# The last four units of the output projection multiplied block by block, and the final norm taken per block on VectorE

## The chip, the cores and the metric

The kernel runs on the 8 cores of one Trainium2 chip. Every core runs the same program on its own slice of the work and exchanges nothing with the others. The metric is device time in microseconds (us) of the slowest core; less is better. The engines of a core are called by the profile's names: PE (TensorE, matrix products), PEld (its weight load), DVE (VectorE), ACT (ScalarE), POOL (GpSimd), SP (SyncE, which here issues every DMA).

## The reference

One decoder layer on `x` (2048 tokens by 1024), then a final RMSNorm. The stretch that the change touches is the end:

```python
merged = jax.nn.sigmoid(ga) * y_a + jax.nn.sigmoid(gb) * y_b
x = x + gate[:, None, :] * (merged @ w_out[l])
return rms_norm(x, g_final)      # x * rsqrt(mean(x*x) + 1e-6) * g_final
```

Ahead of it stand an adaptive RMSNorm of `x`, one wide input projection, a sliding-window attention (branch A), a forgetting attention over all earlier tokens (branch B), and their projections `y_a` and `y_b`.

## The kernel before, in words

Each core owns two blocks of 128 tokens (block 0 is block c, block 1 is block c + 8). Keys and values of all tokens are computed in a first stage; the second stage (queries, gates, attention, projections) is for the two own blocks alone.

**The order by hand.** `second_stage()` returns one list of steps, `order`. Every engine's program walks the same list and emits its own part of each step, so the list sets the order of each engine's queue. Engines wait for one another by semaphores alone.

**Weights in parts.** Matrix products run in a reduced fp32 format, so a number is split in a rounded part (`hi`) and a rest (`lo`), and each product is three matmuls, hi x hi, hi x lo, lo x hi (`three`, L884 to L886). Weights come in units of 128 rows by 1024 columns, 512 KB. `load_unit` fetches one into `raw`, a ring of `RAW = 3` homes; a home may be filled again when the unit that was in it has been split. The step `split` turns a unit into its parts: ACT rounds it (`hi_unit`, L1220, 128x1024), then DVE subtracts the left half and POOL the right half (`lo_unit`, L578, 128x512 each). A split unit lies in one of four homes, two of `wd_hi`/`wd_lo` and two in the tile `h_own`, which is free by then; a unit is split only when the products of the unit four places earlier are done (`unit_done`).

**The end.** Units `U_OA..` and `U_OB..` (four each) are the branches' projections, `U_OUT..U_OUT+7` the output projection. The merged activations are transposed (`turn_m`) into `mT_hi`, `mT_lo`. `out` multiplies output unit `kt` with block `b`: two halves of 512 columns, three matmuls each. Each of the four (block, half) pairs has its own PSUM bank and sums over the eight units. Before, units 0 to 5 were taken with block 0 and block 1 in turn, and units 6 and 7 with block 0 first and then with block 1. Then come:

- `residual`: DVE multiplies the products by the gate row (L1802, reads PSUM) and adds `x` (L1803, reads SBUF twice) to give `res`, in one part of 1024 columns for block 0 and two of 512 for block 1; ACT squares each part with a running sum (L1438); POOL multiplies `res` by the final gain `g_final` into `scaled`, which lies in the tile `gates` (L815): all of block 0 and the right half of block 1;
- `roots`: DVE takes the left half of block 1 times the gain (L1808), then both blocks' sums together through mean plus epsilon (L1810, L1813), reciprocal (L1455), ACT's square root (L1441), three steps that refine it (L1457 to L1459) and the scale (L1815);
- `normalize`: ACT scales block 0 (L1446) and DVE block 1 (L1821); SP stores each block (512 KB, L751) and waits for both stores.

Of the kernel before, what the change touches and what calls it, by code (L numbers as in the profile page):

```python
# [71 lines left out]
U_LATE = U_OB + 2  # L72
RAW = 3
# [45 lines left out]
def second_stage():  # L119
# [115 lines left out]
    window_products(1)  # L235
    turn(last, 4)
    window_products(2)
    turn(last, 5)
# [3 lines left out]
    order.append(("split", U_OB + 2))  # L242
    order.extend([("y", 1, 0, 0), ("y", 1, 0, 1), ("gate_heads", last // 2), ("split", U_OB + 3)])
    order.extend([("y", 1, 1, 0), ("y", 1, 1, 1), ("split", U_OUT)])
# [14 lines left out]
def build(nc, I, out):  # L259
# [25 lines left out]
    raw_units = [u for u in range(UNITS) if u not in LATE_WV]  # L285
# [19 lines left out]
    def sem(name):  # L305
        return stack.enter_context(nc.semaphore(name))

    with ExitStack() as stack:
# [115 lines left out]
        raw_loaded = [sem(f"raw_loaded{i}") for i in range(RAW)]  # L424
        late_loaded = [sem(f"late_value_unit_loaded{i}") for i in range(2)]
# [85 lines left out]
        gain_by_vector = sem("final_gain_applied_by_vector")  # L511
        gain_by_pool = sem("final_gain_applied_by_pool")
# [85 lines left out]
        def wait_raw(eng, u):  # L598
            if u in LATE_WV:
                eng.wait_ge(late_loaded[u - LATE_WV[0]], 16)  # L600
            else:
                eng.wait_ge(raw_loaded[raw_no[u] % RAW], 16 * (raw_no[u] // RAW + 1))

# [11 lines left out]
        with nc.Block() as block:  # L615

            @block.sync
            def _(sp):
# [92 lines left out]
                for step, *what in order:  # L711
                    if step == "split" and what[0] not in LATE_FETCH or step == "fetch":

                        if what[0] + RAW < UNITS:
                            load_unit(what[0] + RAW)
# [13 lines left out]
                    elif step == "load_v":  # L729
                        load_v(what[0])  # L730
                    elif step == "load_gates":
# [15 lines left out]
                    elif step == "normalize":  # L747

                        for b in (1, 0):
                            sp.wait_ge(out_ready[b], 1)  # L750
                            sp.dma_start(out[b], scaled[:, b, :]).then_inc(out_stored, 16)  # L751
                sp.wait_ge(out_stored, 32)
# [3 lines left out]
            def _(gp):  # L756
# [47 lines left out]
                for step, *what in order:  # L804
# [4 lines left out]
                    elif step == "residual":  # L809

                        b = what[0]
                        cols = slice(0, D) if b == 0 else slice(CH, D)
                        gp.wait_ge(last_loaded, 32)
                        gp.wait_ge(res_ready, 1 if b == 0 else 3)
                        nc.gpsimd.tensor_tensor(scaled[:, b, cols], res[:, b, cols], gf_row[:, cols], ALU.mult).then_inc(gain_by_pool, 1)  # L815
# [65 lines left out]
            def _(pe):  # L881
# [148 lines left out]
                for at, (step, *what) in enumerate(order):  # L1030
# [163 lines left out]
                    elif step == "out":  # L1194
                        k, b = what
                        u = U_OUT + k
                        blk = slice(b * P, (b + 1) * P)
                        if b == 0:
                            wait_lo(pe, u)
                            pe.wait_ge(m_lo_ready, k // 2 + 1)  # L1200
                        if k == 0 and b == 0:

                            pe.wait_ge(turn_free, len(turn_no))
                            pe.wait_ge(value_free, 2 * NH)
                        for half in range(2):
                            cols = slice(half * CH, (half + 1) * CH)
                            last = three(ps[:, TURN + 2 * b + half, :], mT_hi[:, k, blk], mT_lo[:, k, blk],
                                         wd_of(0, u)[:, cols], wd_of(1, u)[:, cols], k == 0, k == KT - 1)
                            if k == KT - 1:
                                last.then_inc(out_half_done, 1)  # L1210
                        if b and k < KT - 1:
                            last.then_inc(unit_done, 1)
# [3 lines left out]
            def _(act):  # L1216
# [103 lines left out]
                for step, *what in order:  # L1320
# [113 lines left out]
                    elif step == "residual":  # L1434
                        b = what[0]
                        for n, cols in enumerate(RESIDUAL_PARTS[b]):
                            act.wait_ge(res_ready, b + n + 1)
                            nc.scalar.activation(m_tok[:, b, cols], res[:, b, cols], ACT.Square, accum_out=squared[:, b + n:b + n + 1]).then_inc(summed, 1)  # L1438
                    elif step == "roots":
                        act.wait_ge(fin_inv, 1)  # L1440
                        nc.scalar.activation(fin[:, 3, :], fin[:, 2, :], ACT.Sqrt).then_inc(fin_root, 1)  # L1441
                    elif step == "normalize":

                        act.wait_ge(fin_ready, 1)
                        act.wait_ge(gain_by_pool, 1)
                        nc.scalar.activation(scaled[:, 0, :], scaled[:, 0, :], ACT.Copy, scale=fin[:, 5, 0:1]).then_inc(out_ready[0], 1)  # L1446
# [3 lines left out]
            def _(dv):  # L1450
# [172 lines left out]
                for step, *what in order:  # L1623
# [170 lines left out]
                    elif step == "residual":  # L1794

                        b = what[0]
# [3 lines left out]
                        for n, cols in enumerate(RESIDUAL_PARTS[b]):  # L1800
                            dv.wait_ge(out_half_done, 2 + b + n if b else 2)
                            step_(nc.vector.tensor_tensor(res[:, b, cols], out_products[:, cols], c_row[:, cols], ALU.mult))  # L1802
                            nc.vector.tensor_tensor(res[:, b, cols], res[:, b, cols], x_own[:, b, cols], ALU.add).then_inc(res_ready, 1)  # L1803
                    elif step == "roots":
                        f = [fin[:, i, :] for i in range(6)]

                        dv.wait_ge(res_ready, 2)
                        nc.vector.tensor_tensor(scaled[:, 1, 0:CH], res[:, 1, 0:CH], gf_row[:, 0:CH], ALU.mult).then_inc(gain_by_vector, 1)  # L1808
                        dv.wait_ge(summed, 2)
                        step_(nc.vector.tensor_scalar(f[1], squared[:, 0:2], 1.0 / D, EPS, ALU.mult, ALU.add))  # L1810

                        dv.wait_ge(summed, 3)
                        step_(nc.vector.scalar_tensor_tensor(f[1][:, 1:2], squared[:, 2:3], 1.0 / D, f[1][:, 1:2], ALU.mult, ALU.add))  # L1813
                        inverse_root(f[1], f[2], f[3], f[4], fin_inv, fin_root, 1)
                        nc.vector.tensor_tensor(f[5], f[3], f[4], ALU.mult).then_inc(fin_ready, 1)  # L1815
                    elif step == "normalize":

                        dv.wait_ge(fin_ready, 1)
                        dv.wait_ge(gain_by_vector, 1)
                        dv.wait_ge(gain_by_pool, 2)  # L1820
# [64 lines left out]
```

## Time and profile before

| | us |
|---|---|
| median of 3 runs | 517.89 (517.2 to 518.49) |
| the profiled execution, device time | 516.8 |
| its span on the slowest core, core 7 | 515.0 |
| spans of the 8 cores | 509.2 to 515.0 |
| busy on core 7: PE / DVE / ACT / POOL | 451.5 / 353.5 / 244.6 / 188.4 |

The span runs from a core's first to its last instruction; the device time of the same execution is 1.8 us more, and the median of the runs is another 1.1 us more. All positions below are microseconds from the start of core 7's span. A timeline shows each instruction with its start, its length and, in brackets, the idle time of its engine before it and what ended that. PE is busy for 88% of the span, but not at the end: its last matmul starts at 502.05.

### The profile page before, as it was taken

Reading aid. Unit: us, or ns where it says so; the run is one execution under the profiler, and the core shown is the slowest. Engines: PE = TensorE matmul, PEld = TensorE weight load, DVE = VectorE, ACT = ScalarE, POOL = GpSimd, SP = SyncE. Lnnn points to the kernel's source line nnn. Section 1 sums busy time; section 2 is a strip of 40 time slices with the busy share of each in tenths; the row PEclk is TensorE's granted clock in tenths of the full one; section 3 lists DMA queues with packets and bytes.
Section 4 is the critical chain, followed back from the end, with each engine's and each line's share of the span. In section 5 each row is a group of like instructions: output and inputs, shape, how many; then the busy total and the mean of one; then the engine's idle time right before and its main releaser. Section 6 shows DMA issues by size and latency. Waiting matters only on the chain.

```text
span 515.0 us, 7565 instructions; the slowest of 8 cores (509.2 to 515.0 us)
## 1 busy us (share of the span) xinstructions
PE 451.5 (88%) x2630; PEld 380.9 (74%) x2630; DVE 353.5 (69%) x680; ACT 244.6 (47%) x461; POOL 188.4 (37%) x206
## 2 busy tenths in 40 slices
PE   2155689999999999999979999999998999999990
PEld 0144688999898989899957887777766777788770
DVE  1899587646877677683587644655678998747736
ACT  2321534422332425142463556655578877873613
POOL 3133351101011111104054763667644544257543
PEclk9977799999999999999999999999999999999997
DMA  7995538564456564633454453568865667724812
GB/s 207 316 309 195 209 57 271 118 223 112 130 183 185 166 190 139 186 93 98 114 197 136 153 171 129 154 192 269 254 240 192 220 232 248 260 81 137 299 56 81
DMA packets 47759, 92.72 MB, mean 180 GB/s; under 512 B 5141, under 2 KB 32213, under 8 KB 44374
## 3 DMA queue, kind: packets, MB, share of 16 engines
q1 hardware_dynamic: 47722, 92.24, 56.4%
q8 instruction: 21, 0.34, 0.3%
q14 instruction: 16, 0.13, 0.1%
HBM read 72.15 MB, written 20.07 MB: 179 GB/s over the span
## 4 chain that ended last, share of the span: by engine, by line
PE 61%; DVE 19%; DMA 6%; ACT 5%; issue 5%; POOL 1%; SPq 1%; DVEq 0%; ACTq 0%; POOLq 0%
PE ps L884 14%; PE ps L886 13%; PE ps L885 13%; PE ps L911 7%; PE ps L912 3%; DMA xt<-in_x_t 3%; DVE part_max L1715 3%; DVE acc L1467 3%; DMA raw<-in_w_values 3%; PE ps L1132 2%; DVE h_own L1724 2%; DVE ada_w L1515 2%; PE ps L1153 2%; ACT h_own L1409 1%; DVE h_own L1492 1%
## 5 line engine op out<-in xcount | busy, mean ns | idle before, releaser
L578 POOL TENSOR_TENSOR wd_lo<-raw,wd_hi 128x512 fp32r<-128x512 f32 (+1 forms) x44 | 72.7, 1652 | 73.4 <-ACT wd_hi L1220 72.5
L911 PE MATMUL ps<-h_ring,wk_hi 128*128 128x512 f32 x224 | 79.4, 397 | 2.2 <-DVE k_sum L1500 2.2
L803 POOL TENSOR_TENSOR k_lo<-k_sum,k_hi 128x256 fp32r<-128x256 f32 x32 | 23.4, 737 | 143.7 <-ACT k_hi L1255 143.6
L578 DVE TENSOR_TENSOR wd_lo<-raw,wd_hi 128x512 fp32r<-128x512 f32 x42 | 32.9, 786 | 48.5 <-ACT wd_hi L1220 48.3
L1220 ACT ACTIVATE wd_hi<-raw 128x1024 fp32r<-128x1024 f32 x44 | 46.3, 1058 | 40.7 <-PE ps L886 37.1
L884 PE MATMUL ps<-wv_hi,h_ring 128*128 128x264 f32 (+1 forms) x224 | 63.8, 285 | 0.0
L885 PE MATMUL ps<-wv_lo,h_ring 128*128 128x264 f32 (+1 forms) x224 | 63.3, 282 | 0.0
L886 PE MATMUL ps<-wv_hi,h_ring 128*128 128x264 f32 (+1 forms) x224 | 63.2, 282 | 0.0
L912 PE MATMUL ps<-h_ring,wk_lo 128*128 128x256 f32 x224 | 62.7, 280 | 0.0
L884 PE MATMUL ps<-wd_hi,h_own 128*128 128x512 f32 (+1 forms) x144 | 58.2, 404 | 3.0 <-DVE wd_lo L578 3.0
L885 PE MATMUL ps<-wd_lo,h_own 128*128 128x512 f32 (+1 forms) x144 | 55.5, 386 | 0.0
L1255 ACT ACTIVATE k_hi<-k_sum 128x256 fp32r<-128x256 f32 x32 | 13.4, 419 | 88.5 <-DVE k_sum L1500 46.7
L886 PE MATMUL ps<-wd_hi,h_own 128*128 128x512 f32 (+1 forms) x144 | 55.4, 385 | 0.0
L911 PEld LDWEIGHTS ps<-h_ring,wk_hi 128*128 128x128 f32 x224 | 42.0, 187 | 11.8 <-DVE k_sum L1500 2.5
L912 PEld LDWEIGHTS ps<-h_ring,wk_lo 128*128 128x128 f32 x224 | 42.3, 189 | 0.0
L884 PEld LDWEIGHTS ps<-wv_hi,h_ring 128*128 128x128 f32 x224 | 42.2, 189 | 0.0
L885 PEld LDWEIGHTS ps<-wv_lo,h_ring 128*128 128x128 f32 x224 | 42.2, 188 | 0.0
L886 PEld LDWEIGHTS ps<-wv_hi,h_ring 128*128 128x128 f32 x224 | 42.1, 188 | 0.0
L1500 DVE TENSOR_REDUCE k_sum<-ps 128x256 f32<-128x512 f32 x32 | 21.5, 687 | 29.9 <-PE ps L912 29.1
L1724 DVE TENSOR_TENSOR h_own<-ps,h_own 128x512 fp32r<-128x512 f32 x48 | 32.7, 686 | 9.4 <-ACT h_own L1409 9.3
L1132 PE MATMUL ps<-ident,p 128*128 128x128 f32 x224 | 33.8, 273 | 2.8 <-DVE h_own L1724 2.1
L1399 ACT ACTIVATE p<-ps,neg_m 128x512 f32<-128x512 f32 x48 | 33.0, 695 | 6.4 <-DVE neg_m L1719 6.1
(247 smaller groups left out, 1087.5 us busy)
## 6 DMA issues: line engine op xcount, KB each, us to landing
raw<-in_w_units SPq DMA_DIRECT2D x62, 512.0 KB, 4.5
ada_w<-in_ada_t SPq DMA_DIRECT2D x8, 1025.0 KB, 13.9
xt<-in_x_t SPq DMA_DIRECT2D x8, 1024.0 KB, 8.2
v_parts<-v_st SPq DMA_DIRECT2D x16, 512.0 KB, 3.7
kA<-k_parts SPq DMA_DIRECT2D x8, 1024.0 KB
v<-v_parts SPq DMA_DIRECT2D x8, 1024.0 KB, 6.5
k_parts<-k_hi SPq DMA_DIRECT2D x64, 64.0 KB, 2.3
k_parts<-k_lo SPq DMA_DIRECT2D x64, 64.0 KB, 2.2
```

The source lines that it names most:

```text
L578: engine.tensor_tensor(lo[:, cols], raw_of(u)[:, cols], f32(hi[:, cols]), ALU.subtract).then_inc(done, 1)
L803: gp.tensor_tensor(k_lo[:, idx % 2, :], k_sum[:, idx % 2, :], f32(k_hi[:, idx % 2, :]), ALU.subtract).then_inc(k_lo_ready, 1)
L884: nc.tensor.matmul(o, hi, w_hi, start=begin, stop=False)
L885: nc.tensor.matmul(o, hi, w_lo, start=False, stop=False)
L886: return nc.tensor.matmul(o, lo, w_hi, start=False, stop=end)
L911: nc.tensor.matmul(o, wk_hi[:, k, cols], h[:, k, :], start=(k == 0), stop=False)
L912: return nc.tensor.matmul(o[:, 0:PT_], wk_lo[:, k, cols], h[:, k, 0:PT_], start=False, stop=(k == KT - 1))
L1132: last = nc.tensor.transpose(ps[:, turn_bank[key], s * P:(s + 1) * P], p[:, i % 2, a:a + P], ident[:])
L1220: nc.scalar.activation(unit_parts(u)[0], raw_of(u), ACT.Copy).then_inc(unit_hi, 1)
L1399: nc.scalar.activation(p[:, r, c * CH:(c + 1) * CH], ps[:, score_bank[no], :], ACT.Exp, bias=neg_m[:, r, blk:blk + 1], accum_out=den[:, i ...
L1500: nc.vector.tensor_reduce(k_sum[:, idx % 2, :], src, AX.X, ALU.add).then_inc(k_summed, 1)
L1724: nc.vector.tensor_tensor(pt_of(n)[:, :, 1, :], ps[:, turn_bank[key], :].rearrange("p (s t) -> p s t", s=4), f32(pt_of(n)[:, :, 0, :]), AL ...
```

## The change

It has three parts.

1. The last four output units are multiplied block by block: units 4 to 7 with block 0 (both halves), then units 4 to 7 with the left half of block 1, then with its right half. All four must be split before the first pass reaches them, so the last two splits move ahead of these products. An `out` step is now one half.
2. The final norm is taken per block, all of its wide work but the squares on DVE. `residual`, `roots` and `normalize` become steps of a block or a part, in the order residual of block 0, residual of block 1's left half, roots of block 0, residual of block 1's right half, normalize block 0, roots of block 1, normalize block 1. One DVE instruction (`scalar_tensor_tensor`) multiplies `res` by the scale and by the gain; POOL's and ACT's multiplications fall away. Block 0 is stored whole, block 1 in two halves.
3. Output units 0 to 5 get raw homes of their own, in tiles free by then: two in `res`, four in `p`. Their loads (step `load_out`) wait for no ring home, only (from the third on) for the end of the attention. Units 6 and 7 still use the ring.

```diff
+OWN_RAW = range(U_OUT, U_OUT + 6)
...
     window_products(1)
+    order.append(("load_out", 0))
     turn(last, 4)
     window_products(2)
+    order.append(("load_out", 1))
...
-    for kt in range(KT - 2):
-        order.extend([("out", kt, 0), ("out", kt, 1)] + [("split", U_OUT + kt + 2)])
+    for kt in range(KT // 2):
+        order.extend([("out", kt, 0, 0), ("out", kt, 0, 1), ("out", kt, 1, 0), ("out", kt, 1, 1), ("split", U_OUT + kt + 2)])
         if kt == 1:
             order.extend([("turn_m", 2), ("turn_m", 3)])
-
-    order.extend([("out", kt, b) for b in range(2) for kt in range(KT - 2, KT)])
-    order.extend([("residual", 0), ("residual", 1), ("roots",), ("normalize",)])
+    order.extend([("split", U_OUT + 6), ("split", U_OUT + 7)])
+
+    order.extend([("out", kt, 0, half) for kt in range(KT // 2, KT) for half in range(2)])
+    order.extend([("out", kt, 1, half) for half in range(2) for kt in range(KT // 2, KT)])
+    order.extend([("residual", 0, 0), ("residual", 1, 0), ("roots", 0), ("residual", 1, 1), ("normalize", 0), ("roots", 1), ("normalize", 1)])
...
+            if u in OWN_RAW:
+
+                k = u - U_OUT
+                if k < 2:
+                    return res[:, k, :]
+                return p[:, 1, (k - 2) * D:(k - 1) * D] if k < 5 else p[:, 0, 2 * D:3 * D]
...
+                    elif step == "load_out":
+                        k = what[0]
+
+                        if k >= 2:
+                            sp.wait_ge(used_p, len(value_no))
+                        sp.dma_start(raw_of(U_OUT + k), I["w_units"][U_OUT + k - len(WV)]).then_inc(out_unit_loaded[k], 16)
...
-                        gp.wait_ge(res_ready, 1 if b == 0 else 3)
-                        nc.gpsimd.tensor_tensor(scaled[:, b, cols], res[:, b, cols], gf_row[:, cols], ALU.mult).then_inc(gain_by_pool, 1)
...
-                        nc.scalar.activation(scaled[:, 0, :], scaled[:, 0, :], ACT.Copy, scale=fin[:, 5, 0:1]).then_inc(out_ready[0], 1)
+                        act.wait_ge(fin_inv, b + 1)
+                        nc.scalar.activation(fin[:, 3, b:b + 1], fin[:, 2, b:b + 1], ACT.Sqrt).then_inc(fin_root, 1)
...
-                        nc.vector.tensor_scalar(scaled[:, 1, :], scaled[:, 1, :], fin[:, 5, 1:2], None, ALU.mult).then_inc(out_ready[1], 1)
+                        b = what[0]
+                        if b == 0:
+
+                            dv.wait_ge(summed, 2)
+                            step_(nc.vector.tensor_scalar(fin[:, 1, 1:2], squared[:, 1:2], 1.0 / D, EPS, ALU.mult, ALU.add))
+                        dv.wait_ge(fin_ready, b + 1)
+                        for cols in RESIDUAL_PARTS[b]:
+                            nc.vector.scalar_tensor_tensor(scaled[:, b, cols], res[:, b, cols], fin[:, 5, b:b + 1], gf_row[:, cols],
+                                                           ALU.mult, ALU.mult).then_inc(out_ready[b], 1)
```

What stands in a row on DVE at the end of the program, before (`res` is the residual sum, `fin` the small per-token numbers, `gates` the output tile):

```order
L1802 TENSOR_TENSOR res<-ps,c_row 128x512
L1803 TENSOR_TENSOR res<-res,x_own 128x512
L1802 TENSOR_TENSOR res<-ps,c_row 128x512
L1803 TENSOR_TENSOR res<-res,x_own 128x512
L1808 TENSOR_TENSOR gates<-res,gf_row 128x512
L1810 TENSOR_SCALAR fin<-squared 128x2
...
L1815 TENSOR_TENSOR fin<-fin 128x2
L1821 TENSOR_SCALAR gates<-gates,fin 128x1024
```

and on the same engine now, from block 1's left half on:

```order
L1807 TENSOR_TENSOR res<-ps,c_row 128x512
L1808 TENSOR_TENSOR res<-res,x_own 128x512
L1815 TENSOR_SCALAR fin<-squared 128x1
L1460 RECIPROCAL fin<-fin 128x1
...
L1807 TENSOR_TENSOR res<-ps,c_row 128x512
L1808 TENSOR_TENSOR res<-res,x_own 128x512
L1826 TENSOR_SCALAR fin<-squared 128x1
L1829 SCALAR_TENSOR_TENSOR gates<-res,fin,gf_row 128x1024
...
L1829 SCALAR_TENSOR_TENSOR gates<-res,fin,gf_row 128x512 x2
```

Block 0's scale moved between block 1's two halves, its output behind the second, and the small steps run twice.

SP's queue from the fox projection's loads on, before:

```order
L631 DMA raw<-in_w_units 128x1024 x9
L745 DMA x_own<-in_x_own 128x2x1024
L746 DMA gf_row<-in_g_final 128x1024
L631 DMA raw<-in_w_units 128x1024 x4
L751 DMA out<-gates 128x1024 x2
```

and now:

```order
L643 DMA raw<-in_w_units 128x1024 x4
L748 DMA res<-in_w_units 128x1024
L643 DMA raw<-in_w_units 128x1024
L748 DMA res<-in_w_units 128x1024
L643 DMA raw<-in_w_units 128x1024 x2
L748 DMA p<-in_w_units 128x1024 x4
L763 DMA x_own<-in_x_own 128x2x1024
L764 DMA gf_row<-in_g_final 128x1024
L769 DMA out<-gates 128x1024
L769 DMA out<-gates 128x512 x2
```

The four loads that stood behind `x_own` and `gf_row` are ahead of them, six of them into homes of their own, and the second store is cut in two.

## Rows read from the trace of the kernel before

**Rows 1.** The page's first line: the slowest core's span, all cores' range.

```profile
span 515.0 us, 7565 instructions; the slowest of 8 cores (509.2 to 515.0 us)
```

**Rows 2.** Busy us by stretch: PE, PEld, DVE, ACT, POOL, clock, DMA, GB/s.

```profile
502.30:510.60 8.30, 0.15 (x1) 0.00 (x0) 7.74 (x13) 3.55 (x8) 3.92 (x2) 0.82 0.00 0
```

**Rows 3.** Timeline of PE: start us, us, engine line op out<-in shapes, count.

```profile
472.38 0.39 PE L884 MATMUL ps<-h_own,az_hi 128*128 128x512 f32 x1
...
491.09 0.39 PE L884 MATMUL ps<-wd_hi,mT_hi 128*128 128x512 f32 x1
...
499.25 0.40 PE L886 MATMUL ps<-h_own,mT_lo 128*128 128x512 f32 x1
...
502.05 0.40 PE L886 MATMUL ps<-h_own,mT_lo 128*128 128x512 f32 x1
```

**Rows 4.** Timeline of DVE, ACT and POOL behind the last products, some rows.

```profile
499.75 1.22 DVE L1802 TENSOR_TENSOR res<-ps,c_row 128x1024 f32<-128x1024 f32 x1 [5.10 <-PE ps L886]
...
502.27 1.06 ACT L1438 ACTIVATE p<-res 128x1024 f32<-128x1024 f32 x1 [8.35 <-DVE res L1803]
502.41 2.34 POOL L815 TENSOR_TENSOR gates<-res,gf_row 128x1024 f32<-128x1024 f32 x1 [6.60 <-DVE res L1803]
502.87 2.42 DVE L1803 TENSOR_TENSOR res<-res,x_own 128x512 f32<-128x512 f32 x1
...
505.22 0.68 DVE L1802 TENSOR_TENSOR res<-ps,c_row 128x512 f32<-128x512 f32 x1
...
505.93 0.69 DVE L1803 TENSOR_TENSOR res<-res,x_own 128x512 f32<-128x512 f32 x1
...
506.66 0.63 ACT L1438 ACTIVATE p<-res 128x512 f32<-128x512 f32 x1 [0.60 <-DVE res L1803]
506.77 1.58 POOL L815 TENSOR_TENSOR gates<-res,gf_row 128x512 f32<-128x512 f32 x1 [2.02 <-DVE res L1803]
507.14 1.23 DVE L1810 TENSOR_SCALAR fin<-squared 128x2 f32<-128x2 f32 x1
507.19 0.19 ACT L1438 ACTIVATION_READ_ACCUMULATOR p<-res 128x1 f32 x1
508.41 0.16 DVE L1813 SCALAR_TENSOR_TENSOR fin<-squared,fin 128x1 f32<-128x1 f32 x1
...
508.80 0.20 ACT L1441 ACTIVATE fin<-fin 128x2 f32<-128x2 f32 x1 [1.42 <-DVE fin L1455]
...
509.83 1.15 ACT L1446 ACTIVATE gates<-gates,fin 128x1024 f32<-128x1024 f32 x1 [0.82 <-DVE fin L1815]
509.83 0.75 DVE L1821 TENSOR_SCALAR gates<-gates,fin 128x1024 f32<-128x1024 f32 x1
```

**Rows 5.** Groups by line and shape: busy us, mean ns of one.

```profile
L1515 DVE SCALAR_TENSOR_TENSOR raw<-raw,c_row 128x1024 f32<-128x1024 f32 x8 | 9.7, 1215 | 0.0
```

**Rows 6.** DMA issues: KB each, median us from issue to landing.

```profile
k_parts<-k_hi SPq DMA_DIRECT2D x64, 64.0 KB, 2.3
...
out<-gates SPq DMA_DIRECT2D x2, 512.0 KB, 3.1
```

**Rows 7.** Timeline of the splits of late units on ACT, DVE and POOL.

```profile
481.99 3.49 POOL L578 TENSOR_TENSOR h_own<-raw,h_own 128x512 fp32r<-128x512 f32 x2 [0.72 <-ACT h_own L1220]
...
484.27 1.76 DVE L578 TENSOR_TENSOR h_own<-raw,h_own 128x512 fp32r<-128x512 f32 x1
...
487.32 0.69 DVE L578 TENSOR_TENSOR wd_lo<-raw,wd_hi 128x512 fp32r<-128x512 f32 x1
...
487.43 1.75 POOL L578 TENSOR_TENSOR wd_lo<-raw,wd_hi 128x512 fp32r<-128x512 f32 x1 [1.95 <-ACT wd_hi L1220]
...
492.86 1.06 ACT L1220 ACTIVATE h_own<-raw 128x1024 fp32r<-128x1024 f32 x1 [1.17 <-DMA raw<-in_w_units]
```

**Rows 8.** Timeline: ACT rounds the last unit of branch B's projection.

```profile
467.20 1.06 ACT L1220 ACTIVATE h_own<-raw 128x1024 fp32r<-128x1024 f32 x1 [0.68 <-DMA raw<-in_w_units]
```

**Rows 9.** The line that loads units, behind 440 us: issue to landing.

```profile
DMA to landing us min/median/max: 3.2/4.5/9.2
```

More of the change, by code:

```diff
@@ L284, in build @@
     LATE_WV = WV[2:]
-    raw_units = [u for u in range(UNITS) if u not in LATE_WV]
+    raw_units = [u for u in range(UNITS) if u not in LATE_WV and u not in OWN_RAW]
     raw_no = {u: n for n, u in enumerate(raw_units)}
@@ L424, in build @@
         raw_loaded = [sem(f"raw_loaded{i}") for i in range(RAW)]
+        out_unit_loaded = [sem(f"out_unit_loaded{i}") for i in range(len(OWN_RAW))]
         late_loaded = [sem(f"late_value_unit_loaded{i}") for i in range(2)]
@@ L712, in _ @@
                     if step == "split" and what[0] not in LATE_FETCH or step == "fetch":
[L714 to L715 removed]
+                        if what[0] not in OWN_RAW and raw_no[what[0]] + RAW < len(raw_units):
+                            load_unit(raw_units[raw_no[what[0]] + RAW])
                     elif step == "forget_rows":
@@ L1194, in _ @@
                     elif step == "out":
-                        k, b = what
+                        k, b, half = what
                         u = U_OUT + k
-                        blk = slice(b * P, (b + 1) * P)
-                        if b == 0:
+                        blk, cols = slice(b * P, (b + 1) * P), slice(half * CH, (half + 1) * CH)
+                        if b == 0 and half == 0:
                             wait_lo(pe, u)
                             pe.wait_ge(m_lo_ready, k // 2 + 1)
[L1201 to L1211, printed above, removed]
+                            if k == 0:
+                                pe.wait_ge(turn_free, len(turn_no))
+                                pe.wait_ge(value_free, 2 * NH)
+                        last = three(ps[:, TURN + 2 * b + half, :], mT_hi[:, k, blk], mT_lo[:, k, blk],
+                                     wd_of(0, u)[:, cols], wd_of(1, u)[:, cols], k == 0, k == KT - 1)
+                        if k == KT - 1:
+                            last.then_inc(out_half_done, 1)
+                        elif k < KT // 2 and b and half:
                             last.then_inc(unit_done, 1)
@@ L1799, in _ @@
                             dv.wait_ge(last_loaded, 32)
[L1800 to L1803, printed above, removed]
+                        dv.wait_ge(out_half_done, 3 + n if b else 2)
@@ L1804, in _ @@
+                        step_(nc.vector.tensor_tensor(res[:, b, cols], out_products[:, cols], c_row[:, cols], ALU.mult))
+                        nc.vector.tensor_tensor(res[:, b, cols], res[:, b, cols], x_own[:, b, cols], ALU.add).then_inc(res_ready, 1)
                     elif step == "roots":
-                        f = [fin[:, i, :] for i in range(6)]
-                        dv.wait_ge(res_ready, 2)
-                        nc.vector.tensor_tensor(scaled[:, 1, 0:CH], res[:, 1, 0:CH], gf_row[:, 0:CH], ALU.mult).then_inc(gain_by_vector, 1)
@@ L1809, in _ @@
[L1809 to L1814, printed above, removed]
+                        b = what[0]
+                        f = [fin[:, i, b:b + 1] for i in range(6)]
```

50 lines of the change are left out of this document (24 added, 26 removed).

## The prediction, made before the changed kernel was run

> **What bounds the kernel now.** I read the spans first, then the busy time by stretch, then the timeline of the end, and last the rows of the splits, because the change asks more of them. The slowest core's span is 515.0 us [rows 1], in an execution of 516.8, so 1.8 lie around the span; the median of the runs, 517.89, is 1.1 above this execution. I take differences from the trace and put them on the median.
>
> PE is dense through the output projection. From the first matmul of output unit 4 (491.09) to the last of all (502.05) lie 47 steps [rows 3], 10.96 / 47 = 0.233 us each, with no gap. Then comes an end of 515.0 - 502.05 = 12.95 us in which PE does nothing and DVE is the bound: busy 7.74 of 8.30 us [rows 2]. That end has three parts: DVE's chain from 499.75 to 509.83, ACT's scaling to 510.98, and 4.02 us from there to the span's end for the stores [rows 1, 4].
>
> Within the chain two rows are out of scale. The addition of `x` on 512 columns takes 0.69 us at 505.93 and 2.42 at 502.87, and a two-column instruction takes 1.23 at 507.14 where the like one at 508.41 takes 0.16 [rows 4]. Beside each of the long ones POOL runs its multiplication by the gain (2.34 from 502.41, 1.58 from 506.77) [rows 4]. So POOL's help costs DVE 1.73 + 1.07 = 2.8 us on the path. The Trainium skill, SBUF — State Buffer, section "SBUF: two separate sides", calls the port pair that the two engines share an exclusive lock that the loser waits for whole; by that rule these two rows are waits, and the trace agrees with its 2.42 against 0.69.
>
> **Part 2, the norm per block on DVE, with part 1's earlier block 0.** When can DVE start? Before, the last matmul for block 0 started at 499.25 and DVE at 499.75 [rows 3, 4], so 0.50 from the start of a last matmul. With the new order 24 matmuls stand behind block 0's last and 12 behind that of block 1's left half: 24 x 0.233 = 5.6, so block 0 is ready at 502.05 - 5.6 + 0.50 = 496.95, the left half at 502.05 - 2.8 + 0.50 = 499.75, the right half at 502.55, if PE ends when it did.
>
> Pitches, from [rows 4] where POOL doesn't stand beside: from block 0's first multiplication to its square 502.27 - 499.75 = 2.52; for a half, multiplication to addition 505.93 - 505.22 = 0.71, one more 512-column step (507.14 - 505.93) / 2 = 0.60, first multiplication to square 506.66 - 505.22 = 1.44; a square of 512 with its sum 507.19 + 0.19 - 506.66 = 0.72; the small steps 508.41 to 509.83 = 1.42, of which 0.39 lie ahead of the square root and 1.03 from its start. The fused instruction does not stand in this end; the same form on 1024 columns takes 1.215 [rows 5]. I use that, and 0.60 per 512. Walked through:
>
> Residual of block 0: 496.95, its square starts at 499.47, all beside products. Residual of the left half: 499.75 to 499.75 + 1.31 = 501.06; its square runs 501.19 to 501.91 on ACT. Roots of block 0: DVE is ready for the root at 501.06 + 0.39 = 501.45, but ACT's queue has that square ahead of it until 501.91, so the root starts at 501.93 and DVE is through at 502.96. What is queued behind it is the residual of the right half, ready at 502.55: it starts 0.4 late, 502.96 to 504.27. Normalize block 0: one small step (0.20) and 1.215, to 505.7; the last square ended at 504.40 + 0.72 = 505.1, hidden. Roots of block 1: 1.42, to 507.1. Normalize block 1: 0.60 + 0.68, to 508.4. Before, the last compute ended at 510.98. Saved: 2.6 us.
>
> Cross-check: before, 8.4 us lay between the right half's readiness (502.55) and the last compute, 2.8 of them lock time, so 5.6 without; now it is 5.85. The computing side gains by the lock, then, and by nothing else: the residual of block 0 goes under products (2.4 less behind them), but DVE gets block 0's output (1.2), the slower form of block 1's (1.215 for 0.75 [rows 4, 5]) and a second round of small steps (1.2 to 1.4).
>
> **The stores.** Before, two stores of 512 KB were issued back to back and landed in 3.1 [rows 6]. Now block 0's leaves at 505.7 and is in flight during the roots; the last one is 256 KB. No row shows a 256 KB store to `out`; 64 KB stores took 2.3 and 512 KB 3.1 [rows 6]. Bounds: 0 to 0.8 saved. I take 2.5, so 0.6, as the engines are otherwise idle. The Trainium skill, DMA: Bandwidth & Descriptors, section on the anatomy of one DMA, fits 2.0 us fixed plus bytes over 436 GB/s, for another way of issuing; an estimate by it is 2.6, so the saving would be 0.5 and the sum 0.1 less.
>
> **Part 1, what the four units need.** PE reaches unit 7 after three units of six matmuls: 491.09 + 18 x 0.233 = 495.29. Before, it had taken 12 per unit until there. Each split costs DVE's and POOL's halves, and these two exclude each other too: the pair of unit 4 ran from 487.32 to 487.43 + 1.75 = 489.18, 1.86 us; two units in a row ran from 481.99 to 484.27 + 1.76 = 486.03, 4.04 for two [rows 7]. Units 5, 6 and 7 are now wanted in a row. ACT rounds them at about 487.3, 488.4 and 491.1 (unit 7 is free to go when unit 3's products end at 491.09), each ahead of the pair that waits. So the pairs run back to back: 489.18 + 3 x 2.02 = 495.2, against 495.29 wanted. That is a margin of 0.1. With 1.86 a pair the margin is 0.5; with 0.3 more a pair PE stalls 0.8. I take 0.1 of stall and keep 0 to 0.8.
>
> **Part 3, the raw homes.** Before, ACT waited 1.17 for unit 7's raw until 492.86 [rows 7]; its POOL half would then end near 495.8, 0.5 after PE wants it. The own homes take that wait away, so they pay for part 1 and for nothing else: PE had no gap there [rows 3]. Cost: the same bytes, five more DMA issues in SP's queue. Six loads move ahead of `x_own` and `gf_row`; these are wanted at 496.95 only, behind nearly all of the products. Two of the loads now stand between those of branch B's last units. The unit at 467.20 was waited for (0.68) by ACT, but PE wanted its product at 472.38 [rows 3, 8]: 467.20 + 1.06 + 0.69 = 469.0, a lead of 3.4. I cost it at nothing.
>
> **Sum.** 2.6 + 0.6 - 0.1 = 3.1. Span 515.0 - 3.1 = 511.9, this execution 513.7, median 517.9 - 3.1 = **514.8**. Bounds of the unknown terms: 2.6 + 0 - 0.8 = 1.8 and 2.6 + 0.8 + 0 = 3.4, so 514.5 to 516.1, and about 0.6 on either side for how the median itself scatters. A measurement of this kernel tells 0.3%, 1.55 us, from no change, so "faster" is below 516.3.
>
> **Rivals.**
> A, slower: the lock on the last four units. If no DVE half fits beside another, each pair costs POOL's 1.75 and DVE's 1.76 in full [rows 7], 3.5 a unit; four end at 487.32 + 14.0 = 501.3, PE stalls 6.0, and the time is 514.7 + 6.0 = 520.7. It turns slower from 3.2 us a unit. For it: DVE's 1.76 rows exist. Against: such a row contains POOL's time, and the two in a row took 2.02 each. 0.05. A weaker form, 2.3 to 2.7 a unit, stalls 1.2 to 2.8 and gives 515.9 to 517.5: 0.06, most of it no change.
> B, no change: the early loads share the DMA engines with branch B's last unit. Landings here went from 3.2 to 9.2 [rows 9]; 6.0 late less the 3.4 of lead stalls PE 2.6: 517.4. Against: SP issues them behind that stage's own. 0.06.
> C, no change: the fused instruction with a pointer and two SBUF inputs costs double, 2.4 more in all, time 517.2. Against: 1.215 in eight like rows. 0.03.
> D, more gained: on other cores or executions PE does wait for late raw weights, and the homes end that. The median's 1.1 over this execution bounds it: 513.7. Against: nothing in core 7's rows. 0.08.
>
> **Numbers.** Forecast 0.72, A 0.11, B 0.06, C 0.03, D 0.08. Faster by over 0.3%: 0.72 + 0.08 + 0.02 of A = 0.82; within: 0.04 + 0.06 + 0.03 = 0.13; slower: 0.05. The range, 513.4 to 516.7, holds the forecast with scatter and D and the mild part of A.
>
> **What would show it.** In the changed profile: the 512-column additions all near 0.69 and no two-column step above 0.2; the square root of block 0 held by the left half's square; DVE's last output ending 6.4 us behind the start of PE's last matmul, where ACT's ended 8.9 behind it before; the last store landing in about 2.5; PE without a gap at unit 7's first matmul. It is wrong if PE's last matmul moves later by over half a microsecond, or if the residual of block 0 doesn't start under the products.

## The result and the profile after

| | before | after |
|---|---|---|
| median of 6 runs, us | 517.81 (517.09 to 518.53) | 512.68 (512.34 to 515.6) |
| ratio, 95% interval | | 0.9905 (0.9886 to 0.9924) |
| profiled execution, us | 516.8 | 513.19 |
| its span on the slowest core | 515.0 (core 7) | 511.5 (core 1) |
| PE's last matmul starts at | 502.05 | 502.86 |
| from that start to the end of the last compute | 8.93 | 6.10 |
| from the end of the last compute to the span's end | 4.02 | 2.54 |

Faster, as forecast, by 4.9 us (3.9 to 5.9) where 3.1 were predicted. The median lies 0.7 below the range's low end. The profiled pair alone differs less (3.6 us), since the slowest core of the profiled execution after reached its last matmul 0.8 later than that of before. Here and in the experiments, executions in which one die ran at a lower granted clock are left out of the ratios.

"The end" is from here on what lies between the start of PE's last matmul and the end of a core's span. It is the same on all cores: 12.9 to 13.1 us before, 8.5 to 8.9 after. The slowest core's end went from 12.95 to 8.64, so 4.3 shorter, where the prediction's two terms make 3.2 (2.6 and 0.6).

The timeline of DVE and ACT behind block 0's last product, of the changed kernel (start us, us, engine line op tiles shapes, idle before), to be held against [rows 4]:

```profile
497.76 1.23 DVE L1807 TENSOR_TENSOR res<-ps,c_row 128x1024 f32<-128x1024 f32 x1 [3.82 <-PE ps L897]
...
501.21 0.69 DVE L1808 TENSOR_TENSOR res<-res,x_own 128x512 f32<-128x512 f32 x1
...
501.94 0.63 ACT L1447 ACTIVATE p<-res 128x512 f32<-128x512 f32 x1 [0.51 <-DVE res L1808]
...
502.57 0.19 ACT L1451 ACTIVATE fin<-fin 128x1 f32<-128x1 f32 x1
...
502.79 0.16 DVE L1462 TENSOR_TENSOR fin<-fin 128x1 f32<-128x1 f32 x1 [0.62 <-ACT fin L1451]
...
502.86 0.40 PE L897 MATMUL ps<-h_own,mT_lo 128*128 128x512 f32 x1
...
503.44 0.68 DVE L1807 TENSOR_TENSOR res<-ps,c_row 128x512 f32<-128x512 f32 x1
504.16 0.69 DVE L1808 TENSOR_TENSOR res<-res,x_own 128x512 f32<-128x512 f32 x1
504.77 0.15 DVE L1826 TENSOR_SCALAR fin<-squared 128x1 f32<-128x1 f32 x1
...
504.95 1.29 DVE L1829 SCALAR_TENSOR_TENSOR gates<-res,fin,gf_row 128x1024 f32<-128x1024 f32 x1
...
506.77 0.16 DVE L1462 TENSOR_TENSOR fin<-fin 128x1 f32<-128x1 f32 x1 [0.27 <-ACT fin L1451]
...
507.55 1.41 DVE L1829 SCALAR_TENSOR_TENSOR gates<-res,fin,gf_row 128x512 f32<-128x512 f32 x2
```

Block 0's residual starts 5.1 us before PE's last matmul does, under the products. Both 512-column additions behind it take 0.69, none 2.42, and the small steps, on one column now, take 0.15 or 0.16. The wait of 0.62 is that for block 0's square root, which stands behind the left half's square in ACT's queue; the wait of 0.27 is that for block 1's. The last output ends at 508.96.

The stores of the changed kernel (KB each, median us to landing), and under it the least, median and greatest landing of the line that issues them:

```profile
out<-gates SPq DMA_DIRECT2D x1, 512.0 KB, 2.6
out<-gates SPq DMA_DIRECT2D x2, 256.0 KB, 2.1
```

```profile
DMA to landing us min/median/max: 2.1/2.1/2.6
```

The same line for the stores of the kernel before:

```profile
DMA to landing us min/median/max: 2.7/3.1/3.6
```

The 3.1 of [rows 6] was the middle of two landings, 2.7 for the first store issued and 3.6 for the second. The span ends with the second, so the last store went from 3.6 to 2.1.

When the bytes moved is seen in the busy share of the DMA engines, in tenths, over 40 equal slices. Before, core 7, from 510 to 515 us:

```profile
DMA  0000000000087999889996999789997930000000
```

and in the changed kernel, core 1, from 506 to 512:

```profile
DMA  0000000899999996100007999999993000000000
```

Before, the bytes of both blocks go out in one stretch of 2.7 us (511.4 to 514.1), all of it behind the last compute (510.98), and the second store's have to follow the first's. Now block 0's 512 KB go out from 507.05 to 508.55, beside DVE's chain, and only block 1's two halves are left, in a stretch of 1.5 us (509.15 to 510.65).

The splits of the last four units in the changed kernel, POOL and DVE:

```profile
488.23 3.44 POOL L588 TENSOR_TENSOR wd_lo<-p,wd_hi 128x512 fp32r<-128x512 f32 x2 [1.97 <-ACT wd_hi L1229]
491.75 3.33 POOL L588 TENSOR_TENSOR h_own<-raw,h_own 128x512 fp32r<-128x512 f32 x2
```

```profile
490.44 1.78 DVE L588 TENSOR_TENSOR h_own<-raw,h_own 128x512 fp32r<-128x512 f32 x1
```

POOL goes through the four in one row, 1.7 us each; DVE's halves slip between and are the ones delayed (1.78 for 0.69). Unit 7 is ready at 491.75 + 3.33 = 495.1, and PE takes it up at 496.09. ACT's rounding of that unit, which waited for a DMA in [rows 7], now waits for PE, that is for a free home of the split unit:

```profile
492.15 1.06 ACT L1229 ACTIVATE h_own<-raw 128x1024 fp32r<-128x1024 f32 x1 [1.74 <-PE ps L897]
```

### The profile page after: what moved, and what is told of

Its sections match the earlier page's. It is cut to its first block and busy times, and to the rows that moved or that the text cites. A ratio compares the mean times of both kernels' runs of the same rounds, so it can differ in the third digit from the quotient of the medians.

```text
span 511.5 us, 7562 instructions; the slowest of 8 cores (506.8 to 511.5 us)
## 1 busy us (share of the span) xinstructions
PE 455.1 (89%) x2630; PEld 384.6 (75%) x2630; DVE 355.2 (69%) x687; ACT 242.4 (47%) x461; POOL 183.6 (36%) x204
## 5 line engine op out<-in xcount | busy, mean ns | idle before, releaser
L588 POOL TENSOR_TENSOR wd_lo<-raw,wd_hi 128x512 fp32r<-128x512 f32 (+1 forms) x40 | 65.5, 1638 | 67.9 <-ACT wd_hi L1229 67.1
L922 PE MATMUL ps<-h_ring,wk_hi 128*128 128x512 f32 x224 | 80.8, 402 | 2.2 <-DVE k_sum L1505 2.2
L588 DVE TENSOR_TENSOR wd_lo<-raw,wd_hi 128x512 fp32r<-128x512 f32 x38 | 31.6, 832 | 46.9 <-ACT wd_hi L1229 46.7
L1229 ACT ACTIVATE wd_hi<-raw 128x1024 fp32r<-128x1024 f32 x40 | 42.0, 1056 | 38.3 <-PE ps L897 35.1
```

Of the source, the lines that this page charges most:

```text
L588: engine.tensor_tensor(lo[:, cols], raw_of(u)[:, cols], f32(hi[:, cols]), ALU.subtract).then_inc(done, 1)
L922: nc.tensor.matmul(o, wk_hi[:, k, cols], h[:, k, :], start=(k == 0), stop=False)
L1229: nc.scalar.activation(unit_parts(u)[0], raw_of(u), ACT.Copy).then_inc(unit_hi, 1)
```

## Experiments

Ratios are to executions of the kernel before on the same chip and in the same sitting. The medians of the kernel before went from 515.8 to 518.6 us there, so the absolute times of the expectations, which start from 517.8, are read as differences. The end is read from all 8 cores of one profiled execution of each kernel. "Last compute" is the time from the start of PE's last matmul to the end of the last compute instruction.

| kernel | last compute | the end | ratio (95%) |
|---|---|---|---|
| before | 8.93 | 12.9 to 13.1 | 1 |
| changed | 6.10 | 8.5 to 8.9 | 0.9905 (0.9886 to 0.9924) |
| homes alone | 8.92 | 12.9 to 13.0 | 0.9993 (0.9970 to 1.0015) |
| norm alone, ring, old order | 8.55 | 11.0 to 11.3 | 0.9956 (0.9936 to 0.9977) |
| changed, old order | 8.55 | 11.0 to 11.1 | 0.9954 (0.9931 to 0.9977) |
| joint norm on DVE, ring, old order | 7.73 | 10.8 to 11.0 | 0.9950 (0.9930 to 0.9970) |
| changed, no homes | 6.10 | 8.6 to 8.9 | 0.9947 (0.9920 to 0.9974) |
| changed, stores late | 6.10 | 10.5 to 10.7 | 0.9953 (0.9930 to 0.9975) |
| changed, POOL beside | 8.66 | 11.2 to 11.3 | 0.9968 (0.9951 to 0.9986) |
| changed, again | 6.10 | 8.5 to 8.8 | 0.9895 (0.9859 to 0.9931) |
| waits filled | 5.25 | 8.3 to 8.5 | 0.9905 (0.9872 to 0.9938) |
| waits filled, again | 5.25 | 8.4 to 8.5 | 0.9893 (0.9857 to 0.9928) |
| waits filled, one store | 5.25 | 8.3 to 8.6 | 0.9891 (0.9848 to 0.9934) |

(In the norm alone, two of the eight cores, at a lower granted clock in the last products, showed 8.25 and ends of 10.8 and 11.1; in the changed kernel again two such cores showed 6.0.)

**Homes alone.** The kernel before with part 3 of the change only.

```diff
+OWN_RAW = range(U_OUT, U_OUT + 6)
...
-    raw_units = [u for u in range(UNITS) if u not in LATE_WV]
+    raw_units = [u for u in range(UNITS) if u not in LATE_WV and u not in OWN_RAW]
```

> The kernel before with the six raw homes alone; product order and norm are the old ones. Theory 1 (all of the gain lies behind the last product: lock time, stores, order): 517.8, and 12.95 us from the start of PE's last matmul to the span's end, as before. Theory 2 (the early loads also shorten PE's side, which would explain why the median fell by 5.1 where the end of the profiled cores shrank by 4.3 only): 517.0 with the same end.

Measured: the end unchanged, ratio 0.9993; between 1.5 us gained and 0.8 lost. The homes by themselves bring nothing that shows, but this interval, which is that of the slowest core, doesn't exclude the 0.8 us of theory 2. The mean of the eight cores' spans scatters less: 511.4 here (10 executions) and 511.5 for the kernel before (32), a difference of 0.1 with an interval of 0.35 either way. So the homes alone do not bring every core 0.8 us forward.

**Norm alone.** The kernel before with part 2 only.

```diff
-    for kt in range(KT // 2):
+    for kt in range(KT - 2):
...
-    order.extend([("split", U_OUT + 6), ("split", U_OUT + 7)])
-
-    order.extend([("out", kt, 0, half) for kt in range(KT // 2, KT) for half in range(2)])
-    order.extend([("out", kt, 1, half) for half in range(2) for kt in range(KT // 2, KT)])
+    order.extend([("out", kt, b, half) for b in range(2) for kt in range(KT - 2, KT) for half in range(2)])
```

(taken from the changed kernel, with the homes taken out as well)

> The norm per block on DVE alone, with the old order of products and the raw ring. Walked through with the rows of the changed kernel: block 0 ready 2.8 us later than there, DVE never waits for products again, its last output ends 8.75 us behind the start of PE's last matmul, stores 2.5: an end of 11.3 and a time of 516.2 in theory 1. If the lock and the stores were all and the product order nothing, it would be 8.6 and 513.5.

Measured: last compute 8.55 (expected 8.75), end 11.0 to 11.3 (11.3). Without POOL's help, but with the old order, the last compute comes only 0.4 earlier than before: nearly all that the lock gave back is spent on the work that DVE took over. What the kernel gains here is mostly in the stores, 2.5 to 2.7 behind the last compute at full clock for 4.0 to 4.1 before.

This run also shows what rival D asked for, a core on which PE waits for late raw weights in the ring. On cores 0 and 5, at the full granted clock, the output projection took 24.0 and 24.4 us for 23.1. PE and ACT of core 5:

```profile
487.93 0.47 PE L875 MATMUL ps<-wd_hi,mT_hi 128*128 128x512 f32 x1 [0.96 <-issue]
```

```profile
484.92 1.06 ACT L1209 ACTIVATE wd_hi<-raw 128x1024 fp32r<-128x1024 f32 x1 [2.98 <-DMA raw<-in_w_units]
```

The eight cores of the kernel before and of the joint norm below, with the same ring and order, show no such gap, and neither core was the slowest of its execution.

**Changed kernel, old order.** The same edit of the order, homes kept.

> The changed kernel with the last units in the old order of products (homes and norm per block stay). Theory 1: as the norm alone, end 11.3, time 516.2. Theory 2: 0.8 less, 515.4.

Measured: 8.55 and 11.0 to 11.1 again, ratio 0.9954 next to 0.9956. So the block-by-block order is worth 8.55 - 6.10 = 2.45 us of the end, given the norm per block. A kernel with the new order and the joint norm was not run.

**Joint norm.** Old order and ring, everything on DVE, but one chain of small steps for both blocks, as before.

```diff
-    order.extend([("residual", 0, 0), ("residual", 1, 0), ("roots", 0), ("residual", 1, 1), ("normalize", 0), ("roots", 1), ("normalize", 1)])
+    order.extend([("residual", 0, 0), ("residual", 1, 0), ("residual", 1, 1), ("roots",), ("normalize", 0), ("normalize", 1)])
```

> The old order of products, ring, POOL and ACT out of the norm, fused instruction on DVE, but one joint chain of small steps for both blocks, as before. Theory 1: DVE's last output 7.65 us behind the start of PE's last matmul, end 10.2 to 10.5, time 515.1 to 515.4, so better than the norm per block under the same order of products (11.3). If taking the norm per block is worth something by itself, it is slower than that one.

Measured: last compute 7.73 (7.65 expected), 0.8 before the norm per block under the same order of products. The end, 10.8 to 11.0, misses the 10.2 to 10.5 expected and is about 0.2 shorter than the norm per block's only: its stores are closer together, its 256 KB stores landed in 2.7 instead of 2.1, and the span ended 3.1 us behind the last compute instead of 2.5. The times of the two (0.9950 and 0.9956) can't be told apart. DVE's rows of core 1:

```profile
500.95 0.69 DVE L1786 TENSOR_TENSOR res<-ps,c_row 128x512 f32<-128x512 f32 x1
...
502.28 0.16 DVE L1792 TENSOR_SCALAR fin<-squared 128x2 f32<-128x2 f32 x1
503.23 0.16 DVE L1794 SCALAR_TENSOR_TENSOR fin<-squared,fin 128x1 f32<-128x1 f32 x1 [0.78 <-ACT p L1427]
...
504.65 2.61 DVE L1801 SCALAR_TENSOR_TENSOR gates<-res,fin,gf_row 128x1024 f32<-128x1024 f32 x3
```

Here all output (2.61) stands behind the last square and its 0.78 of wait. In the norm per block part of it fills that wait, but the small steps run twice. By itself the norm per block loses 0.8 of DVE's time. What it brings under the new order can only be estimated: in the joint kernel DVE takes 6.3 us from the start of the right half's multiplication (500.95) to its last output (507.26), and with the new order that multiplication could start when its products are ready, 0.5 behind the start of the last matmul, which makes 6.8. By this estimate the new order would take 0.9 off the joint norm's 7.73, and the norm per block another 0.7.

**Changed kernel, no homes.** Units 0 to 5 back in the ring of three.

> The changed kernel without the raw homes (ring of three as before). Theory 1: the end is 8.6 us; unit 7's POOL half ends 0.5 after PE wants it, so PE stalls about 0.5 and the time is 513.2. Theory 2: 0.8 more, 514.0. If the homes are needed for nothing: 512.7 and no stall.

Measured: the end is that of the changed kernel, ratio 0.9947, by the middles 2.2 us less gained than with the homes in the first comparison. From the first matmul of the output projection to the last it takes 23.1 on the changed kernel's cores, and here 23.6 to 25.3 at the full granted clock. PE and ACT of core 0:

```profile
495.37 0.47 PE L877 MATMUL ps<-h_own,mT_hi 128*128 128x512 f32 x1 [1.01 <-issue]
```

```profile
486.12 1.06 ACT L1211 ACTIVATE wd_hi<-raw 128x1024 fp32r<-128x1024 f32 x1 [1.85 <-DMA raw<-in_w_units]
487.97 1.06 ACT L1211 ACTIVATE wd_hi<-raw 128x1024 fp32r<-128x1024 f32 x1 [0.78 <-DMA raw<-in_w_units]
489.68 1.06 ACT L1211 ACTIVATE h_own<-raw 128x1024 fp32r<-128x1024 f32 x1 [0.66 <-DMA raw<-in_w_units]
492.36 1.06 ACT L1211 ACTIVATE h_own<-raw 128x1024 fp32r<-128x1024 f32 x1 [1.61 <-DMA raw<-in_w_units]
```

Each of the four last units waits for its raw. The prediction had counted unit 7's wait alone, though in the kernel before ACT waits for the raw of units 5 and 6 too:

```profile
488.27 1.06 ACT L1220 ACTIVATE wd_hi<-raw 128x1024 fp32r<-128x1024 f32 x1 [0.99 <-DMA raw<-in_w_units]
490.63 1.06 ACT L1220 ACTIVATE h_own<-raw 128x1024 fp32r<-128x1024 f32 x1 [1.30 <-DMA raw<-in_w_units]
```

There PE takes twelve matmuls a unit and doesn't feel it; in the new order it takes six. The trace names no engine for PE's wait ("issue"); that it ends when POOL's half of the unit does (493.56 + 1.71 = 495.27) is read from the row below.

```profile
493.56 1.71 POOL L578 TENSOR_TENSOR h_own<-raw,h_own 128x512 fp32r<-128x512 f32 x1 [0.95 <-ACT h_own L1211]
```

**Stores late.** The changed kernel, but both blocks stored whole when both are done.

```diff
-                        b = what[0]
-                        for n, cols in enumerate(RESIDUAL_PARTS[b]):
-                            sp.wait_ge(out_ready[b], n + 1)
-                            sp.dma_start(out[b][:, cols], scaled[:, b, cols]).then_inc(out_stored, 16)
+                        if what[0] == 1:
+                            sp.wait_ge(out_ready[0], 1)
+                            sp.wait_ge(out_ready[1], 2)
+                            for b in range(2):
+                                sp.dma_start(out[b], scaled[:, b, :]).then_inc(out_stored, 16)
```

> The changed kernel with both blocks stored whole and back to back when block 1 is done. If the early store of block 0 is what took 1.5 us off the stores: last compute to span's end 4.0 to 4.4 us as before, end 10.1 to 10.5, time 514.3 to 514.6. By the 0.6 of the prediction: end 9.3, time 513.3.

Measured: last compute 6.10 as in the changed kernel, end 10.5 to 10.7. From the last compute to the span's end it takes 4.4 to 4.6 (expected 4.0 to 4.4), where the changed kernel has 2.4 to 2.8. So the changed kernel's way of storing is worth 1.9 us, three times the term of the prediction. The edit takes back two things at once, block 0's early store and block 1's halves; the last run of this section parts them.

**POOL beside.** The changed kernel with POOL's two multiplications at their old places, as extra work whose result nobody reads.

```diff
+                    elif step == "residual" and what != [1, 0]:
+
+                        b = what[0]
+                        cols = slice(0, D) if b == 0 else slice(CH, D)
+                        gp.wait_ge(last_loaded, 32)
+                        gp.wait_ge(res_ready, 1 if b == 0 else 3)
+                        nc.gpsimd.tensor_tensor(p[:, 1, b * D:b * D + cols.stop - cols.start], res[:, b, cols], gf_row[:, cols], ALU.mult).then_inc(gain_by_pool, 1)
```

> The changed kernel with POOL's two multiplications by the gain put back at their old places as extra work into a free tile; the output does not use them. Lock theory: DVE's 512-column addition behind block 0 takes about 2.2, and DVE's output of block 0 waits some 1.3 for the second: end 11.4, time 515.5. If the long rows had another cause: end 8.6, time 512.7.

Measured: last compute 8.66, 2.56 later than without, end 11.2. Core 0:

```profile
498.40 2.40 POOL L834 TENSOR_TENSOR p<-res,gf_row 128x1024 f32<-128x1024 f32 x1 [5.32 <-DVE res L1816]
498.47 0.69 DVE L1815 TENSOR_TENSOR res<-ps,c_row 128x512 f32<-128x512 f32 x1 [0.25 <-PE ps L905]
499.20 2.15 DVE L1816 TENSOR_TENSOR res<-res,x_own 128x512 f32<-128x512 f32 x1
...
504.39 2.39 DVE L1837 SCALAR_TENSOR_TENSOR gates<-res,fin,gf_row 128x1024 f32<-128x1024 f32 x1
504.43 1.27 POOL L834 TENSOR_TENSOR p<-res,gf_row 128x512 f32<-128x512 f32 x1 [3.64 <-DVE res L1816]
```

DVE's addition, with two inputs in SBUF, ends 0.55 behind POOL's instruction (501.35 against 500.80), and takes 2.15 instead of 0.69; the multiplication with one input in PSUM runs beside POOL at its usual 0.69. The fused output, 1.2 alone, takes 2.39 beside POOL's 1.27. So POOL's work costs DVE 1.5 and 1.1 on the path. The Trainium skill, SBUF — State Buffer, section "SBUF: two separate sides", says that DVE with two SBUF inputs and a GpSimd instruction that reads SBUF lock each other out of the port pair that they share: the one that starts first has it for its whole instruction, and the other waits. The sizes of both waits agree with that. The order doesn't in the second: DVE's row starts at 504.39, 0.04 ahead of POOL's, and DVE is the one that waited.

**Changed kernel again.** The same text, elsewhere.

> The changed kernel once more, on another chip, with many executions of the kernel before beside it. Theory 1: the time falls by what the end falls, 4.3 us, ratio 0.9917; the 5.1 of the first comparison was 4.3 and scatter. Theory 2: 5.1 again, ratio 0.990.

Measured: 0.9895 (0.9859 to 0.9931), 3.6 to 7.3 us; end 8.5 to 8.8. Theory 1's 0.9917 and theory 2's 0.990 both lie in the interval here and in that of the first comparison. The difference isn't settled by these times; the last item of the section on the prediction comes back to it.

**Waits filled.** An attempt to beat the changed kernel: DVE has two waits for the square root, 0.62 and 0.27.

```diff
                     nc.vector.reciprocal(inv, v).then_inc(inv_sem, 1)
+                    if beside:
+                        beside()
...
+                        def beside():
+                            if b == 0:
+                                nc.vector.tensor_tensor(scaled[:, 1, left], res[:, 1, left], gf_row[:, left], ALU.mult).then_inc(gained, 1)
+                            else:
+                                nc.vector.scalar_tensor_tensor(scaled[:, 0, right], res[:, 0, right], fin[:, 5, 0:1], gf_row[:, right],
+                                                               ALU.mult, ALU.mult).then_inc(out_ready[0], 1)
...
+                        nc.scalar.activation(scaled[:, 1, 0:CH], scaled[:, 1, 0:CH], ACT.Copy, scale=fin[:, 5, 1:2]).then_inc(left_ready, 1)
```

> The changed kernel with DVE's two waits for the square root filled: the gain of block 1's left half in the first, the right half of block 0's output in the second; ACT then scales block 1's left half beside DVE's right half. Expected: end 8.0 instead of 8.6, time 512.1. If ACT's and DVE's halves end together and SP's second issue is what counts: 8.3.

Measured: last compute 5.25, 0.85 earlier, but the end 8.3 to 8.5, 0.3 shorter (0.6 expected, or 0.3 if SP's second issue counts). Two halves that become ready together leave SP with two issues in a row and both 256 KB in flight, 3.1 to 3.3 from the last compute to the span's end for 2.4 to 2.8 before. The same kernel again:

> The kernel with the filled waits once more, since only few of its executions were undisturbed. Its end was 8.4 against 8.7: 0.3 less than the changed kernel in the same comparison, ratio 0.991.

Measured: end 8.4 to 8.5, ratio 0.9893 next to the changed kernel's 0.9895 in the same comparison: not to be told apart in time.

**Waits filled, one store.** Block 1 as one store of 512 KB behind both halves.

> The filled waits, with block 1 stored whole once both its halves are ready. The last compute ends 5.25 behind the start of PE's last matmul as there; one store of 512 KB lands in 2.6, as block 0's did, so from the last compute to the span's end 3.0 instead of 3.15, end 8.25. If two stores in flight are no worse than one: 8.4.

Measured: 8.3 to 8.6, as with two, and 3.1 to 3.3 from the last compute to the span's end. One store of twice the size and two at once cost the same here. Next to the 4.4 to 4.6 of stores late, where block 1 is whole as well, block 0's early store is worth 1.3; next to the changed kernel's 2.4 to 2.8, cutting block 1 in halves that become ready 0.7 apart is worth another 0.5 to 0.6.

## Why the prediction was right or wrong

- **The bound and the lock: right.** The end is DVE's, and POOL's multiplications cost it 2.8 by [rows 4]; put back beside the changed kernel they cost 2.56.
- **The walk through DVE's chain: right, 0.25 off.** 6.35 was worked out behind the last matmul, 6.10 measured. The right half's residual was to start 0.4 late, and did by 0.1 (503.44 where its products were ready 0.5 behind 502.86): the square root started right behind the last square, and the small steps on one column are a little shorter.
- **"The computing side gains by the lock and by nothing else": right as a net, and its terms too.** It gave 2.4 to the residual under the products, 1.2 and 0.5 to DVE's added output, 1.2 to 1.4 to the second round of small steps. Measured: before, 8.93. Without the 2.8 of lock it would be 6.1; DVE's added output brings it to 7.73 (joint norm), so 1.6. The norm per block adds 0.8 (8.55), less than a whole second round, since part of the output fills a wait. The block-by-block products take 2.45 off (6.10).
- **The stores: this step failed.** The sum has 0.6 here, bounded by 0 and 0.8; measured were 4.02 - 2.54 = 1.5. The prediction took 3.1 us as the landing before. The 3.1 is the middle of two, and the span ends with the second, at 3.6, since the first one's 512 KB are ahead of it; now it is 2.1. It did not count as a gain that block 0's bytes are gone before the last store is issued, which is the larger part (1.3 of 1.9 by the experiments). The bound from the 64 KB stores (2.3) was none either: the last 256 KB store landed sooner than 64 KB amid other traffic. The estimate by the Trainium skill, DMA: Bandwidth & Descriptors, section on the anatomy of one DMA (2.6 for 256 KB), is for another way of issuing; the measured 2.1 decides.
- **The last four units: right in sign, the margin mis-sized.** No stall was measured on the changed kernel's cores at full clock (0.1 predicted), with a margin of 1.0 us instead of 0.1. The 2.02 a pair was read off the end of DVE's delayed half (486.03). POOL's own row in [rows 7] has 3.49 for two, 1.75 a unit, and it is POOL's pace that counts, 1.7 here.
- **The raw homes: right that they bring nothing alone (0.9993), too small in what they carry.** Without them PE lost 0.5 to 2.2 us on the eight cores, not 0.5, since all four last units wait for their raw and not the seventh alone. Two counts in the text of that part are off without consequence: SP has one more issue than before (the third store) and not five, and four loads, not six, moved ahead of `x_own`.
- **Rivals.** A (a stall by the lock) and C (a dear fused instruction) didn't happen; the fused one measured 1.2 to 1.3 for 1024 columns, as its form did in [rows 5]. B didn't either: the last unit of branch B came later, ACT waited 1.51 instead of 0.68 for it on core 1, and PE showed no wait for it. D's wait exists, on two cores of the norm alone, but homes alone, which take it away, bring nothing that shows.
- **The sign "PE's last matmul moves later by over half a microsecond" came up.** On the slowest core it went from 502.05 to 502.86, though the time fell. The output projection itself takes 23.1 in both, so the shift lies ahead of it and is no stall of its units. The mean over the cores of that start was 499.1 before, 500.0 and 499.6 in the changed kernel, 497.7 with homes alone, 498.0 in the old order; these are single executions, on more than one chip, and in the 499.6 two cores are 2.4 late by their clock, so they show no pattern.
- **What is left.** With the terms as measured, 2.8 + 1.5 and no stall, the sum is 4.3 and the time 513.5, just inside the range. The first comparison's middle says 4.9 (and the medians 5.1), the second 5.4; both intervals reach down below 4.3, to 3.9 and 3.6. The mean of the eight cores' spans scatters less. In three kernels whose program ahead of the norm is the changed one's it fell by what the end fell: by 1.8 (interval 0.5 either way) and 1.8 with POOL beside, by 2.6 (0.4) and 2.4 in stores late, by 4.8 (0.6) and 4.55 with the waits filled. That speaks against a gain ahead of the last matmul. In the last sitting it fell by more than the end: by 5.05 (0.9) and 4.3 in the changed kernel again, by 5.6 (0.8) and 4.5 with the waits filled again. Both are held against the same eight executions of the kernel before, whose mean was 512.4, where 20 earlier ones on that chip had 511.7. So the 0.8 us between 513.5 and the measured median isn't traced to anything in the program and stays open.

The row in which ACT waited for branch B's last unit, in the changed kernel:

```profile
468.06 1.06 ACT L1229 ACTIVATE h_own<-raw 128x1024 fp32r<-128x1024 f32 x1 [1.51 <-DMA raw<-in_w_units]
```

## What to carry to other kernels

Where an end consists of a few transfers, read the landing of the last one (the greatest, not the middle) and ask what of the others can be gone by then: sending block 0's output early and cutting the last store was worth 1.9 us here, with the same compute instructions. Helping out with a second engine is only help where the two don't exclude each other: 3.9 us of POOL's multiplications cost DVE 2.8 on the path, and doing that work in fused instructions on DVE cost 1.6. Reordering products so that one block ends early takes the first block's work off the end, and needs weights that are there: without the homes part of the gain was lost again to PE's waits, while the homes alone gained nothing. The norm per block lost 0.8 of DVE's time against the joint one under the old order; that it gains under the new one is an estimate, as said above.

## What the runs showed of the hardware

- DVE with two inputs in SBUF was held up while POOL ran (2.15 and 2.39 us for 0.69 and 1.2), with one in PSUM it was not (0.69).
- A 512 KB store with no other issued in the 2 us behind it landed in 2.6 us, and the second of two 512 KB stores issued 0.4 apart in 3.6. The last 256 KB store, issued 0.67 behind another of 256 KB, landed in 2.1:

```profile
508.32 0.34 SPq L769 DMA_DIRECT2D out<-gates  x1
508.99 0.33 SPq L769 DMA_DIRECT2D out<-gates  x1
```

- In two experiments, the changed kernel again among them, two of eight cores ran their last products at a granted clock of 0.81, which is neither of PE's two levels (1.2 and 2.4 GHz, 0.5 and 1), without a gap in PE's work. In the changed kernel again these are cores 2 and 3; core 2's clock stood at 1.00 until 483 us, PE being busy without a gap since 480, and was 0.81 from 484 on, while cores 0 and 1 stayed at 1.00. The output projection then took 25.5 us for 23.1. Why these cores and not the others is open. The table of core 2, changed kernel again (us, busy PE, PEld, DVE, ACT, POOL, clock, DMA share, GB/s):

```profile
478.00:491.00 13.00, 12.41 (x54) 10.36 (x55) 11.97 (x14) 8.49 (x11) 8.66 (x6) 0.89 0.54 199
491.00:504.50 13.50, 13.50 (x52) 10.88 (x50) 5.70 (x12) 3.03 (x6) 3.18 (x2) 0.81 0.00 0
```

That core was the slowest of its execution (512.6), so such a stretch on one core by itself can move the time by 2.4 us, half of what the change brings.
